# The FFN down product behind all up tiles: gated values through DRAM, three token groups accumulated in PSUM over the whole inner dimension

### What is the reference?

```python
def conv_ffn(h, lp):
    u, gte = jnp.split(h @ lp['w_ffn_up'], 2, axis=-1)
    u = dwconv3(u, lp['conv_ffn'])
    return (jax.nn.gelu(u) * gte) @ lp['w_ffn_down']
...
    h2 = rmsnorm(x, lp['norm2_g']) * (1 + sc2) + sh2
    x = x + g2 * conv_ffn(h2, lp)
...
    y_prompt = rmsnorm(xp, norm_f_g)
    y_sample = rmsnorm(xs, norm_f_g)
```

### Which lines change?

All 22 up steps now run first. Each tile's gated values (128x1280) are written to a DRAM tensor `fact_kept`. Then the down product runs in three token groups, latent 512, latent 512, context 256. Each group takes 22 steps, one per inner tile; a step multiplies the tile's values of the group with all eight width blocks, and PSUM accumulates over all 22 steps, in eight banks of 512 columns, or four banks in the last group. Weights and values of a step are read from DRAM into a ring of three slots, so `w_down` is read three times. ScalarE rounds both to high parts; low parts are made by GpSimd (half of the weights) and VectorE (the other half and the values). VectorE adds each group once to `x1` (`add_down`), after it has split the inputs of step 2 of the next group. Eight of the ten output blocks are transposed, normalized and stored between steps of the last group, two after it. Loops over steps are unrolled.

The core of the diff (removed lines mostly left out, since they stand above; `...` marks cuts):

```diff
         h2L = view(FREE + KB * T, KB, T, dtype=F32R)
         s5 = Space(FREE + 2 * KB * T)
+        fact = s5(2, T)
         uconv = [s5(ZP - 2), s5(ZP - 2)]
+        SLOTS = 3
+        down_w = [s5(KB, P), s5(KB, P)]
+        down_lo = [view(s5.at - 2 * KB * P + KB * P * s, KB, P, dtype=F32R) for s in range(2)]
+        down_hi = [s5(KB, P, dtype=F32R), s5(KB, P, dtype=F32R)]
+        down_f = [s5(512)]
+        down_fL = [view(s5.at - 512, 512, dtype=F32R)]
+        down_fH = [s5(512, dtype=F32R)]
+        assert s5.at <= X1_AT, s5.at
         s5 = Space(X1_AT + KB * T)
         upad = s5(2, ZP)
         assert s5.at <= RING
+        s5 = Space(FREE + 6 * D + 64)
+        for _ in range(2, SLOTS):
+            down_lo.append(view(s5.at, KB, P, dtype=F32R))
+            down_w.append(s5(KB, P))
+            down_hi.append(s5(KB, P, dtype=F32R))
+        for _ in range(1, SLOTS):
+            down_fL.append(view(s5.at, 512, dtype=F32R))
+            down_f.append(s5(512))
+            down_fH.append(s5(512, dtype=F32R))
+        assert s5.at <= FREE + 2 * KB * T
...
+        DOWN = [(256, 512), (768, 512), (0, 256)]
+        NSTEP = len(DOWN) * FB
+        DOWN_TILE = FFN_TILE + 2 * FB
+        ROUNDED = len(TILES) - 2
+        STAGED = (14 * 16, 15 * 16)
+        RING_IN = 16 * NP
+        Y_BLOCKS = list(range(2, TB)) + [0, 1]
+        def y_step(q):
+            return 2 * FB + 2 + 2 * q
...
+            def keep_fact(f):
+                sp.wait_ge(fact_ready, f + 1)
+                sp.dma_start(dram["fact_kept"][f], fact[:, f % 2, :]).then_inc(stage_out[f % 2], 16)
+            def load_down(j):
+                last = j - SLOTS
+                if last >= 0 and last % FB == FB - 1:
+                    sp.wait_ge(down_done, KB * (last // FB + 1))
+                elif last >= 0:
+                    sp.wait_ge(w_used, DOWN_TILE + last + 1 - last // FB)
+                sp.dma_start(down_w[j % SLOTS].rearrange("p k n -> p (k n)"), dram["w_down"][j % FB]) \
+                    .then_inc(ring_in[j % SLOTS], 16)
+            def load_fact(j):
+                c, f = j // FB, j % FB
+                if c == 0:
+                    sp.wait_ge(stage_out[f % 2], STAGED[f % 2] + 16 * (f // 2) + 16)
+                t0, m = DOWN[c]
+                sp.dma_start(down_f[j % SLOTS][:, 0:m], dram["fact_kept"][f, :, t0:t0 + m]).then_inc(ring_in[j % SLOTS], 16)
+            for f in range(FB):
+                load_up(f)
+                if f >= 2:
+                    keep_fact(f - 2)
+            load_down(0)
+            load_down(1)
+            load_fact(0)
+            keep_fact(FB - 2)
+            sp.wait_ge(w_used, FFN_TILE + 2 * FB)
+            load_fact(1)
+            for j in range(2, SLOTS):
+                load_down(j)
+                load_fact(j)
+            sp.dma_start(gain_f, dram["norm_f"].to_broadcast([P, D])).then_inc(consts_in, 16)
+            keep_fact(FB - 1)
+            def store_y(q):
+                b = Y_BLOCKS[q]
+                sp.wait_ge(y_ready, q + 1)
+                sp.dma_start(dram["y"][b], y_tok[:, q % 4, :]).then_inc(tiles_moved[q % 4], 16)
+            for j in range(SLOTS, NSTEP):
+                load_down(j)
+                load_fact(j)
+                for q in range(TB - 2):
+                    if j == min(y_step(q) + 5, NSTEP - 1):
+                        store_y(q)
+            for q in range(TB - 2, TB):
+                store_y(q)
+            for q in range(4):
+                sp.wait_ge(tiles_moved[q], 64 + 16 * ((TB - 1 - q) // 4 + 1))
             sp.wait_ge(fin_stored, 16)
...
+            def down_bank(c, n):
+                if c < 2:
+                    return PS[:, n, 0:512]
+                return PS[:, n // 2, 256 * (n % 2):256 * (n % 2) + 256]
+            def down_part(j, blocks):
+                c, k = j // FB, j % FB
+                s, m = j % SLOTS, DOWN[c][1]
+                pe.wait_ge(w_split, DOWN_TILE + j + 1)
+                pe.wait_ge(fact_split, 2 * j + 2)
+                for n in blocks:
+                    if k == 0 and c == 1:
+                        pe.wait_ge(down_out, n + 1)
+                    if k == 0 and c == 2:
+                        pe.wait_ge(down_out, KB + n // 2 + 1)
+                    ins = split_mm(down_bank(c, n), down_hi[s][:, n, :], down_lo[s][:, n, :],
+                                   down_fH[s][:, 0:m], down_fL[s][:, 0:m], k == 0 and (c < 2 or n % 2 == 0),
+                                   k == FB - 1 and (c < 2 or n % 2 == 1))
+                    if k == FB - 1 and n < KB - 1:
+                        ins.then_inc(down_done, 1)
+                return ins
+            def turn_y(q):
+                b = Y_BLOCKS[q]
+                pe.wait_ge(down_out, KB * (3 if b < 2 else 1 if b < 6 else 2))
+                if q == 0:
+                    pe.wait_ge(down_out, 2 * KB)
+                if q >= 2:
+                    pe.wait_ge(y_ready, q - 1)
                 for k in range(KB):
+                    ins = pe.transpose(PS[:, 4 + 2 * (q % 2) + k // 4, (k % 4) * P:(k % 4 + 1) * P],
                                        x1[:, k, b * P:(b + 1) * P], ident)
                 ins.then_inc(yt_done, 1)
+            pe.wait_ge(u_copied, FB)
+            for j in range(3):
+                down_part(j, (0, 1, 2, 6, 7))
+            pe.wait_ge(fact_ready, FB)
+            for j in range(3):
+                down_part(j, (3, 4, 5)).then_inc(w_used, 1)
+            for j in range(3, NSTEP):
+                ins = down_part(j, range(KB))
+                ins.then_inc(down_done if j % FB == FB - 1 else w_used, 1)
+                for q in range(TB - 2):
+                    if j == y_step(q):
+                        turn_y(q)
+            for q in range(TB - 2, TB):
+                turn_y(q)
...
+            def square_y(q):
+                act.wait_ge(yt_done, q + 1)
+                if q >= 1:
+                    act.wait_ge(yss_ready, 2 * q)
+                at = 4 + 2 * (q % 2)
+                banks = PS[:, at:at + 2, :].rearrange("p a n -> p (a n)")
+                act.activation(y_sq, banks, ACT.Square, accum_out=tstat[:, 0, q:q + 1]).then_inc(yss_ready, 1)
+                act.wait_ge(yss_ready, 2 * q + 1)
+                act.activation(tstat[:, 1, q:q + 1], tstat[:, 0, q:q + 1], ACT.Sqrt, bias=eps_c[:, 0:1], scale=1.0 / D) \
                     .then_inc(yss_ready, 1)
+            for j in range(NSTEP):
+                slot, m = j % SLOTS, DOWN[j // FB][1]
+                act.wait_ge(ring_in[slot], RING_IN + 32 * (j // SLOTS) + 32)
+                act.activation(down_hi[slot], down_w[slot], ACT.Copy).then_inc(w_round, 1)
+                act.activation(down_fH[slot][:, 0:m], down_f[slot][:, 0:m], ACT.Copy).then_inc(fact_rounded, 1)
+                for q in range(TB - 2):
+                    if j == min(y_step(q) + 3, NSTEP - 1):
+                        square_y(q)
+            for q in range(TB - 2, TB):
+                square_y(q)
...
+            def split_down(j):
+                slot, m = j % SLOTS, DOWN[j // FB][1]
+                dve.wait_ge(w_round, ROUNDED + j + 1)
+                tt(down_lo[slot][:, 0:4, :], down_w[slot][:, 0:4, :], down_hi[slot][:, 0:4, :], ALU.subtract) \
+                    .then_inc(fact_split, 1)
+                dve.wait_ge(fact_rounded, j + 1)
+                tt(down_fL[slot][:, 0:m], down_f[slot][:, 0:m], down_fH[slot][:, 0:m], ALU.subtract).then_inc(fact_split, 1)
+            def add_down(c):
+                t0, m = DOWN[c]
                 for n in range(KB):
+                    dve.wait_ge(down_done, KB * c + (n if c < 2 else n | 1) + 1)
+                    out = PS[:, n, 0:512] if c < 2 else PS[:, n // 2, 256 * (n % 2):256 * (n % 2) + 256]
+                    stt(x1[:, n, t0:t0 + m], out, mod[:, 40 + n, int(c < 2):int(c < 2) + 1], x1[:, n, t0:t0 + m],
+                        ALU.mult, ALU.add).then_inc(down_out, 1)
+            def scale_y(q):
+                dve.wait_ge(yss_ready, 2 * q + 2)
+                V.link(dve.reciprocal(tstat[:, 1, q:q + 1], tstat[:, 1, q:q + 1]))
+                if q == 0:
+                    dve.wait_ge(consts_in, 48)
+                if q >= 4:
+                    dve.wait_ge(tiles_moved[q % 4], 64 + 16 * (q // 4))
+                at = 4 + 2 * (q % 2)
+                banks = PS[:, at:at + 2, :].rearrange("p a n -> p (a n)")
+                stt(y_tok[:, q % 4, :], banks, tstat[:, 1, q:q + 1], gain_f, ALU.mult, ALU.mult).then_inc(y_ready, 1)
+            for j in range(NSTEP):
+                split_down(j)
+                if j % FB == 2 and j >= FB:
+                    add_down(j // FB - 1)
+                for q in range(TB - 2):
+                    if j == min(y_step(q) + 3, NSTEP - 1):
+                        scale_y(q)
+            add_down(2)
+            for q in range(TB - 2, TB):
+                scale_y(q)
...
+            for f in range(1, FB):
+                for n in range(2):
```

(142 more changed lines are left out.)

4 lines of the change are left out of this document (removed).

### What did one profiled run look like?

One profiled execution on the slowest core, in us unless ns is written; L12 is line 12 of the kernel. 1 busy time (PEld: TensorE's weight loads), 2 busy tenths in 40 slices (PEclk: granted clock), 3 DMA queues, 4 the chain that ended last, 5 costly groups with the idle time before them and its releaser, 6 DMA issues.

```text
span 2374.8 us, 51532 instructions
## 1 busy us (share of the span) xinstructions
PE 2236.1 (94%) x22540; PEld 1873.1 (79%) x22540; DVE 1273.9 (54%) x1984; ACT 675.8 (28%) x1159; POOL 726.4 (31%) x306
## 2 busy tenths in 40 slices
PE   5899999999999988899699988999999999999997
PEld 4676776888888878888388877888888888888886
DVE  5867734374767579965656237333343433334345
ACT  5345235434555533334500023110010001001002
POOL 1212101211111122222543443444344344434431
PEclk9999999999999999999899999999999999999999
DMA  7422301224666867764135110111111111111112
GB/s 314 138 73 78 102 11 68 85 80 137 195 188 198 217 196 204 203 184 144 42 124 199 36 36 27 36 36 44 37 36 36 45 36 37 45 36 36 36 36 98
DMA packets 222794, 232.30 MB, mean 98 GB/s; under 512 B 142640, under 2 KB 177584, under 8 KB 221104
## 3 DMA queue, kind: packets, MB, share of 16 engines
q1 hardware_dynamic: 197296, 226.92, 30.5%
q10 hardware_dynamic: 25344, 3.15, 0.9%
HBM read 173.00 MB, written 57.02 MB: 97 GB/s over the span
## 4 chain that ended last, share of the span: by engine, by line
PE 72%; DVE 10%; ACT 6%; issue 4%; DMA 3%; SPq 2%; POOL 2%; ACTq 1%; DVEq 0%; POOLq 0%
PE PS L943 22%; PE PS L944 21%; PE PS L945 21%; DVE buffer L2393 2%; DVE buffer L2392 2%; ACT buffer L1725 1%; POOL buffer L2720 1%; DVE buffer L2189 1%; ACT buffer L1735 1%; DMA buffer<-in_w_ada_first 1%; PE PS L1306 1%; ACTq L1940 1%; ACT buffer L1719 1%; PE PS L1230 1%; DMA buffer<-in_w_ada 1%
## 5 line engine op out<-in xcount | busy, mean ns | idle before, releaser
L943 PE MATMUL PS<-buffer,buffer 128*128 128x512 f32 (+1 forms) x2976 | 1071.0, 360 | 38.5 <-POOL buffer L2720 18.3
L944 PE MATMUL PS<-buffer,buffer 128*128 128x512 f32 (+1 forms) x2976 | 1059.3, 356 | 0.0
L945 PE MATMUL PS<-buffer,buffer 128*128 128x512 f32 (+1 forms) x2976 | 1056.6, 355 | 0.0
L943 PEld LDWEIGHTS PS<-buffer,buffer 128*128 128x128 f32 x2976 | 565.4, 190 | 141.0 <-issue 47.8
L945 PEld LDWEIGHTS PS<-buffer,buffer 128*128 128x128 f32 x2976 | 564.3, 190 | 81.0
L944 PEld LDWEIGHTS PS<-buffer,buffer 128*128 128x128 f32 x2976 | 565.8, 190 | 77.1 <-issue 1.0
L2679 POOL TENSOR_TENSOR buffer<-buffer,buffer 128x1024 fp32r<-128x1024 f32 x84 | 202.7, 2413 | 653.2 <-PE PS L945 555.1
L2620 DVE SCALAR_TENSOR_TENSOR buffer<-PS,buffer,buffer 128x512 f32<-128x512 f32 (+1 forms) x264 | 158.4, 656 | 152.9 <-PE PS L945 152.9
L2680 POOL TENSOR_TENSOR buffer<-buffer,buffer 128x1024 fp32r<-128x1024 f32 x84 | 219.3, 2611 | 6.6
L2596 DVE TENSOR_SCALAR buffer<-buffer,buffer 128x1281 f32<-128x1281 f32 x22 | 34.9, 1586 | 283.8 <-ACT buffer L2040 283.8
L2692 POOL TENSOR_TENSOR buffer<-buffer,buffer 128x1024 fp32r<-128x1024 f32 x28 | 72.1, 2576 | 353.1 <-ACT buffer L1837 353.1
(11 more groups left out here) (226 smaller groups left out, 2464.9 us busy)
## 6 DMA issues: line engine op xcount, KB each, us to landing
buffer<-in_w_up SPq DMA_DIRECT2D x44, 512.0 KB, 3.5
buffer<-in_w_in SPq DMA_DIRECT2D x42, 512.0 KB, 5.3
ops_kept<-buffer SPq DMA_DIRECT2D x40, 512.0 KB, 5.4
buffer<-ops_kept SPq DMA_DIRECT2D x80, 256.0 KB, 3.4
buffer<-in_w_ada SPq DMA_DIRECT2D x32, 512.0 KB, 4.2
buffer<-rkv_kept SPq DMA_DIRECT2D x120, 128.0 KB, 3.5
buffer<-in_w_down SPq DMA_DIRECT2D x22, 512.0 KB, 3.5
buffer<-in_x SPq DMA_DIRECT2D x20, 512.0 KB, 7.9
```

The source lines that it names most:

```text
L943: mm(out, w_hi, x_hi, start=start, stop=False)
L944: mm(out, w_hi, x_lo, start=False, stop=False)
L945: return mm(out, w_lo, x_hi, start=False, stop=stop)
```

### How long did it take before?

| what | us |
|---|---|
| median of 3 runs (lowest to highest) | 2378.06 (2372.96 to 2378.76) |
| the profiled execution, its own time | 2376.84 |
| its span in the trace | 2374.8 |
| TensorE busy in the span | 2236.1 (94%) |
| VectorE, ScalarE, GpSimd busy | 1273.9, 675.8, 726.4 |
| mean granted clock of TensorE, as a share of 2.4 GHz | 0.986 |
| TensorE busy from 1340 to 2330 us (FFN) | 973.89 of 990 |
| DMA rate in that stretch | 37 GB/s |
| chain that ended last: TensorE's share | 72% |

### What was expected?

The prediction took TensorE to bound the feed-forward stage, busy 100 of 100 us. It summed 2378 - 4 - 3 + 22 + 5 + 3 = 2401 us, lowered to 2399 for long runs of equal matmuls, range 2384 to 2413.

### Did it help?

The kernel now needs 1.2% more time.

The changed kernel takes 2406.23 us (median of 4 runs, 2400.68 to 2408.95), against 2375.51 us for the kernel before in the same comparison: a ratio of 1.012 (95% interval 1.0105 to 1.0135), 31 us slower.

A forecast was written before the change was run, and what follows sets the result against it.

The forecast's parts named there:

- Matmul work unchanged: In the down product: the 1,584 matmuls stay, 72 per inner tile in 13.7 us, so the product itself gains nothing.
- long runs of equal matmuls: On TensorE: these may save some time, taking the forecast from 2401 to 2399 us.
- Fewer adds bring nothing: On VectorE, off the path: single adds of 1.81 us already hide behind matmuls, so fewer bring next to nothing.
- The handover chain: At each change of group: TensorE's bank waits for a late-requested step's transfer, rounding, split and add, some 8 us.
- The clock behind the wait: After each change of group: reduced granted clock adds 3 us, making 11 us per change, +22 us for two.
- The start of the down product: At its start, TensorE waits for VectorE's last values and splits: +5 us.
- The last group's refills: In the last group: a slot's refill takes 6.4 us against two steps of 2.7, partly hidden by transposes: +3 us.
- The tail and the early output: After the last matmul: tail falls from 25.1 to 12.5 us, eight blocks' transposes add 8.9 us: net -4 us.
- The way to the other side: Handovers cost only a few microseconds each, the clock holds, the shorter tail prevails: about 2370 us; chance of faster 0.08.

### Why was the prediction right?

The forecast was slower, 2399 us with a range of 2384 to 2413; the kernel took 2406.23 us against 2375.51 before.

**The main cause** of the slowdown is a refill chain on the path of each change of token group. VectorE adds a finished group to `x1` only behind its splits for step 2 of the next group, and with three ring slots the weights and values of that step are requested only when the group's last matmul has freed a slot. TensorE stood 8.7 and 8.0 us at the two changes of group, and ran at half clock for a few microseconds behind each. With the adds moved ahead of the split of step 1, and three slots kept, both waits were gone and the kernel took 2387.55 us, 18.7 us less. With the order kept and five slots, they were gone as well, with all other waits of the down product but the 3.1 us at its start, and it took 2366.95 us, 39 us less, at the same DRAM traffic.

**Matmul work unchanged: right.** TensorE ran 22,540 instructions before and after. The 2 us that I took off for long runs of equal matmuls did not appear: at full clock the starts of 512-column matmuls are 0.23 us apart and those of 256-column ones 0.12, in both kernels.

**Fewer adds bring nothing: right, but on a wrong reading.** I wrote of single adds of 1.81 us; that row holds three adds, 0.6 us each. Either way they were hidden: in the kernel before, TensorE waited 0.2 us for an add between 1455 and 2350 us.

**The handover chain: right in mechanism, small errors inside.** I had 8 us, rounded up from 7.4: 4.5 for the transfers, 1.5 rounding, 0.7 for a split, 0.7 for an add. The trace has 0.33 for the issue, 4.02 for the transfers, 1.07 until VectorE starts, 0.69 and 1.67 for its two splits, 0.67 for the add: 8.7 us with the short gaps. VectorE's splits are the term that I had too small. There are two of them and not one, and the values' split takes 0.68 us while GpSimd is idle (in the run with the adds ahead of the split of step 2) but 1.75 while GpSimd splits its half, as this stretch of the changed kernel's timeline shows:

```profile
2062.28 0.69 DVE L2648 TENSOR_TENSOR buffer<-buffer,buffer 128x512 fp32r<-128x512 f32 x1 [13.75 <-ACT buffer L2095]
2062.32 1.77 POOL L2787 TENSOR_TENSOR buffer<-buffer,buffer 128x512 fp32r<-128x512 f32 x1 [14.34 <-ACT buffer L2095]
2062.89 1.75 DVE L2651 TENSOR_TENSOR buffer<-buffer,buffer 128x512 fp32r<-128x512 f32 x1
```

VectorE's second operation ends 0.55 us after GpSimd's, as if it had begun only when GpSimd was done. The Trainium skill, SBUF — State Buffer, section "SBUF: two separate sides", says that a VectorE operation with two SBUF inputs and a GpSimd operation that reads SBUF take turns on a shared pair of ports, each holding it for the whole instruction. The trace agrees: 0.55 us is most of the 0.68 that the split takes alone. That GpSimd was the cause was not tested by a run of its own.

**The clock behind the wait: right, if somewhat large.** I added 3 us per change of group, since a mostly idle stretch of the kernel before was followed by a granted clock of 0.50. After the first change of group the clock was 0.50 to 0.59 and nine matmuls took 3.98 us instead of 2.1, 1.9 us lost. In all I had 11 us per change of group; the first cost 10.6 (8.7 and 1.9), the second 10.8 (8.0, and about 2.8 of clock, estimated below).

**The start of the down product: too small.** I had 5 us. The trace has 3.1 us for VectorE's last gated values and first splits, and 3.7 us that I had overlooked: the first three steps are issued in two parts, blocks 0, 1, 2, 6, 7 of all three and then blocks 3, 4, 5, so no slot is free until TensorE is in the second round, and step 3's refill comes late. Each wait is followed by a stretch at a lower clock (0.75 and 0.70 in the 5 us windows behind them). With four or five slots the 3.7 us were gone and the 3.1 us stayed.

**The last group's refills: too small.** I had 6.4 us for a refill (transfers, rounding, half a split by GpSimd) against two steps of 2.7, and took 3 us in all, with part hidden behind the transposes. TensorE waited 7.9 us in eight waits, and lost 1.5 us more at the lower clock behind the longest. The refill that begins at 2317.00 took 7.3 us until the matmul that waited for it: 0.33 for the issue, 3.56 for the transfers, 1.07 for the rounding, and 0.69 and 1.42 for VectorE's two splits, which I had not on this chain. With four slots no such wait was left.

**The tail and the early output: right in sign, too small.** I had 12.6 us saved in the tail and 8.9 us paid for eight blocks' transposes, -4 us net. The tail from the last down matmul shrank from 25.5 to 10.2 us, and a block's eight transposes cost 0.87 us in the stream, 7.0 in all: -8 us. The run with five slots and all output behind the last group took 7.1 us more than the five-slot kernel, so early output is worth 7 us, which is most of the 10 us by which five slots beat the kernel before (2366.95 against 2377.31 us in the same comparison).

**The sum.** At the changes of group 16.7 us of waits, 1.9 of clock at the first and about 2.8 at the second (estimated from its windows: 3.5 busy us at 0.50 and 5 at 0.78, so 1.75 and 1.1), together 21.4; at the start 6.8 of waits and about 2.8 of clock (5 us each at 0.75 and 0.70), 9.6; the last group 7.9 of waits and 1.5 of clock, 9.4; the tail -15.3 and the transposes +7.0; the waits of 2.5 us in the last turn of the kernel before, gone. That is 29.6 us of the measured 31. The forecast of +21 to +23 came out low by 5 us at the start and 6 in the last group, and the tail, 4 us better than I had it, partly cancelled these. That the total was no further off is in part luck.

**The way to the other side** (handovers of a few microseconds, about 2370 us) did not happen with three slots, but it is what four and five slots gave: 2375.90 and 2366.95 us.

### What carries over to other kernels?

When an engine's program puts a release (here the adds that free PSUM banks) behind work that itself waits for a refill, the refill's whole latency is inserted where the release is needed; find the last request in that chain and ask what event frees its slot. Here it was worth 18.7 us to move the eight adds ahead of the splits of two steps. Ring depth is counted in consumer time: a refill of about 8 us against steps of 5.5 us is hidden within a group by two steps of lead (11 us). It is not hidden at a boundary where the first step of a group waits for the split of the third, and not where the steps shrink to 2.9 us. A stall of TensorE can cost more than its own length, so look at the waits and at the granted clock behind them.

### What did the runs show of the hardware that I had not expected?

The same wait can have a price in clock or none. In the changed kernel a wait of 3.1 us at the start of the down product was followed by a window at 0.75; in the five-slot kernel a wait of the same length at the same place was followed by this:

```profile
2045.00:2050.00 5.00, 2.52 (x11) 2.12 (x12) 4.14 (x6) 1.58 (x2) 1.76 (x1) 1.00 0.81 279
2050.00:2055.00 5.00, 5.00 (x24) 4.06 (x23) 4.09 (x4) 3.86 (x5) 3.37 (x3) 1.00 1.02 392
```

The Trainium skill, TensorE: Matmul & The Clock Gate, section "Part 1: The HAM clock gate", says that how many matmuls run slowly varies from run to run with the phase of the gate's own count. This pair of traces is in keeping with it, though they are of two kernels and not two runs of one. Among short waits the length does not decide it in the other traces either. A wait of 2.9 us at a change of group was followed by a window at 0.66, and the two of 8.7 and 8.0 us by windows at 0.50 to 0.59. The wait of 2.1 us in the last group was followed by sixteen matmuls at about half speed, while in the four-slot kernel the two waits at the changes of group, 3.0 and 2.6 us, were followed by 0.66 and by 1.00.

In the last group a transfer of 128 KB of values, issued right behind one of 512 KB of weights, took 3.7 us from issue to landing (median), and the weights 3.5 us. So halving the values' columns took little off a refill: 3.54 us until the values landed at the second change of group against 4.02 at the first, and 3.7 against 3.9 by the medians of the last and the first group. It halved the matmuls that hide the refill.
